# A decoder layer step on one core: weight splits moved and halved, an earlier search, last copies given to ScalarE, and the second norm's squares summed by GpSimd

## The chip, the core and the metric

The kernel runs on one NeuronCore of a Trainium2 chip (trn2), in one launch. The metric is device time in microseconds (us) of that core. TensorE (PE) does the matrix products, VectorE (DVE), ScalarE (ACT) and GpSimd (POOL) the elementwise work, and SyncE (SP) issues most transfers. Each engine runs its own queue in order and the queues meet through semaphores.

## What is computed

```python
def layer_back(x, oa, ob, mods, w_out, norm2_g, w_gate_up, w_down):
    x = x + g1 * (o @ w_out)                       # o: both mixers' heads, 1056 x 1024
    xn = rms_norm(x, norm2_g) * (1 + sc2) + sh2    # the second norm
    gate, up = jnp.split(xn @ w_gate_up, 2, axis=-1)
    return x + g2 * ((jax.nn.silu(gate) * up) @ w_down)

# ahead of it, for 1024 prompt tokens and 8 x 4 sample tokens:
mod = silu(c) @ w_ada + b_ada                      # 6 x 1024 columns
qa, ka, va, qb, kb, vb, iq, ik, iw = split((rms_norm(x) * (1 + sc1) + sh1) @ w_in)
qa, ka, qb, kb = rope(rms_norm(each, per head))    # va, vb: neither
I[t, s] = sum_h iw[t, h] * relu(iq[t, h] . ik[s])  # indexer
sel = top_k(causal I, 256)                         # the keys that each query of mixer B may see
```

Mixer A is a dilated window attention, mixer B an attention over the selected keys. All data is float32. Nearly every product is made of three products of rounded parts (high x high, high x low, low x high), so each weight and each activation is first split into a high part (rounded copy, on ScalarE) and a low part (original minus high, on GpSimd or VectorE).

## The kernel before

The program is a row of blocks: `front` (first norm, projections, indexer, search for the top 256), `attention`, `sample_attention`, `back` (output projection, second norm, feed-forward part). At the end of a block the engines meet, and GpSimd's first instruction of the next block starts after the last engine has finished.

**The late part of `front`.** After the indexer there are 9 chunks of 256 columns of `w_in` (`LATE`: qa, qa, ka, ka, kv, qb, qb, va, va), here called chunks 0 to 8. A chunk has 9 units, t = 0 to 8, one per 128 tokens (t = 8 is the 32 sample tokens), so there are 81 units; after each of chunks 0 to 7 come two chunks of `w_ada` (L586) and their small transposes (L597). The work of a unit is spread over the engines:

- TensorE: 24 products of the unit (L641) into one of four banks. The bank is free when ScalarE has read the unit four before.
- ScalarE: copy to `ubuf` (L852, a ring of 4 that is free when the unit four before has been stored), squares per head (L856), the root of the unit before (L833), and `tally_wide` (L969), a part of the search. At t = `SPLIT_AT` = 4 it also rounds the next chunk's weights (`whi`, L828), and at t = 7 it issues the load of the chunk after next, for which it waits until `wlo` of the next chunk is done.
- VectorE: first some steps of the search, then `scale(u - 1)` (L1427, L1430), the division of the unit before by its root.
- GpSimd: `rotate` (L1058 to L1075), gains and rotary. At t = 4, after the rotation of that unit, it makes the low part of the next chunk's weights in one instruction (`wlo`, L1034, 128 x 2048). TensorE can't start the next chunk without it.
- SyncE: stores the unit.

The va chunks (7 and 8) are neither normed nor rotated: there VectorE has only the search, GpSimd only the split. The **search** finds each query's 256th score bit by bit: 80 steps, of which 9 open it (causal mask, counts, signs, orientation), 62 are a `count` (L1344) and a `decide` (L1351 to L1357) for each of 31 bits, and the last 9 make thresholds and the masks of seven tiles (`select`, L1390 to L1405). ScalarE counts two of the seven tiles in `tally_wide`, and `decide` waits for it. The steps are dealt out evenly over 73 slots, the first at unit 3, ahead of `scale`.

In the last chunk TensorE turns the first attention head's operands round (`turn_first_head`, L660: query, key high, key low, in two halves each) after units 6, 7 and 8. The first half is copied out by ScalarE (L1004), the second by VectorE (L1447), which does so after all search steps. Each turn waits until the copies of the turn before are done.

**The start of `back`.** The output projection has 8 tiles d of 128 outputs, each in three thirds of 352 tokens: 3 x 24 products per tile (L2374). VectorE adds the residual (L2595 to L2603), ScalarE squares (`sq`, L2498), and TensorE sums the squares over the partitions with a product with ones (L2358): three per tile, 24 in all, accumulated in three banks. `sums(d - 1)` stands after tile d's thirds, `sums(7)` at the very end. `sq` of a tile waits for the sums of the tile before. Behind them come the root (L2501), VectorE's reciprocal and scaling (L2610, L2626), and the feed-forward part (L2395, L2411), which takes the rest of the time. GpSimd makes the low parts of `w_out` (L2542) and of the first gate weights (L2546) meanwhile.

## Time and profile before

| | us |
|---|---|
| median of 3 runs | 1804.33 (1802.76 to 1805.11) |
| the profiled execution | 1800.94 |
| its span, first to last instruction | 1799.4 |

| engine | busy us | share |
|---|---|---|
| TensorE | 1616.9 | 90% |
| VectorE | 883.5 | 49% |
| ScalarE | 679.6 | 38% |
| GpSimd | 571.3 | 32% |

The shares are means over stages with different limits. The late part of `front` runs from 218.6 to 521.9 us, `back` from about 880 us to the end. The granted TensorE clock is 0.957 of full speed over the span. Line numbers are those of the kernel before.

### The profile page before, as it was taken

To read this page: it belongs to the slowest core of one execution; us is meant where nothing else is said; L and a number is where in the kernel's file an instruction comes from. 1 tells how busy PE (TensorE), PEld (TensorE's weight loads), DVE (VectorE), ACT (ScalarE), POOL (GpSimd) and SP (SyncE) were. 2 spreads that over 40 slices of the span, in tenths; PEclk is the share of its full clock that TensorE was granted. 3 is DMA by queue.
4 is the path that set the end of the run, shared out by engine and by line. 5 is a ranking of instruction groups with operands and counts; after the bars stand their busy time and mean duration, and the time that the engine had idled before them with its cause. 6 is when DMAs were issued, how large, how long until landed. Compare 5 with 4: busy or idle time off the path is not lost.

```text
span 1799.4 us, 29717 instructions
## 1 busy us (share of the span) xinstructions
PE 1616.9 (90%) x10786; PEld 1516.5 (84%) x10786; DVE 883.5 (49%) x1998; ACT 679.6 (38%) x1777; POOL 571.3 (32%) x715
## 2 busy tenths in 40 slices
PE   4696899898958888887699799999999999999998
PEld 3594688898947777775499699999999999999998
DVE  1904888889958888885511721312312303303214
ACT  4414647677327778773311511111021021121111
POOL 2344165657234334302112142232142232232310
PEclk7798999999979999998799899999999999999999
DMA  7700033433432212004620131011111111111002
GB/s 252 259 25 6 24 100 103 162 120 109 146 123 68 90 36 90 7 6 151 218 76 13 47 94 48 24 57 37 46 47 47 47 47 47 47 47 35 12 1 97
DMA packets 138046, 135.30 MB, mean 75 GB/s; under 512 B 7230, under 2 KB 126958, under 8 KB 137303
## 3 DMA queue, kind: packets, MB, share of 16 engines
q1 hardware_dynamic: 111190, 106.43, 18.6%
q10 hardware_dynamic: 25104, 24.64, 4.2%
q0 software_dynamic: 1648, 2.89, 0.5%
q8 instruction: 59, 0.97, 0.2%
q14 instruction: 45, 0.36, 0.1%
HBM read 115.29 MB, written 27.04 MB: 79 GB/s over the span
## 4 chain that ended last, share of the span: by engine, by line
PE 48%; DVE 2%; ACT 1%; DMA 1%; issue 0%; SPq 0%; DVEq 0%; ACTq 0%
PE bank L2395 28%; PE wide L2411 14%; PE bank L2374 5%; PE wide L2358 1%; DVE xn L2626 0%; DVE alo L2636 0%; DVE rstd L2610 0%; DMA out_y_p<-yn 0%; DMA ow<-in_w_out 0%; ACT ahi L2511 0%; DVE yn L2680 0%; ACT gwh L2469 0%; PE bank L2435 0%; ACT L2483 0%; ACT L2501 0%
## 5 line engine op out<-in xcount | busy, mean ns | idle before, releaser
L2647 DVE TENSOR_TENSOR hf<-bank,sg 128x352 f32<-128x352 f32 x66 | 34.6, 525 | 464.6 <-PE bank L2395 455.4
L2556 POOL TENSOR_TENSOR hlo<-hf,hhi 128x352 fp32r<-128x352 f32 x66 | 62.7, 951 | 504.8 <-ACT hhi L2485 504.8
L2395 PE MATMUL bank<-ahi,gwh 128*128 128x352 f32 x1056 | 196.4, 328 | 11.2 <-DVE hf L2647 6.6
L2660 DVE SCALAR_TENSOR_TENSOR x<-wide,modT,x 128x352 f32<-128x352 f32 (+1 forms) x264 | 151.2, 573 | 97.0 <-PE wide L2411 97.0
L2395 PE MATMUL bank<-ahi,gwl 128*128 128x352 f32 x1056 | 194.2, 326 | 0.0
L2395 PE MATMUL bank<-alo,gwh 128*128 128x352 f32 x1056 | 192.3, 324 | 2.0 <-DVE alo L2636 2.0
L2395 PEld LDWEIGHTS bank<-ahi,gwh 128*128 128x128 f32 x1056 | 176.4, 190 | 14.0 <-DVE hf L2647 6.9
L2395 PEld LDWEIGHTS bank<-alo,gwh 128*128 128x128 f32 x1056 | 174.5, 189 | 2.7 <-DVE alo L2636 2.7
L2395 PEld LDWEIGHTS bank<-ahi,gwl 128*128 128x128 f32 x1056 | 176.6, 191 | 0.0
L2411 PE MATMUL wide<-hlo,dwh 128*128 128x352 f32 x528 | 171.3, 325 | 0.0
L2411 PE MATMUL wide<-hhi,dwl 128*128 128x352 f32 x528 | 170.4, 323 | 0.0
L2411 PE MATMUL wide<-hhi,dwh 128*128 128x352 f32 x528 | 170.0, 322 | 0.0
L2483 ACT ACTIVATE sg<-bank 128x352 f32<-128x352 f32 x66 | 30.7, 465 | 356.5 <-PE bank L2395 356.5
L2485 ACT ACTIVATE hhi<-hf 128x352 fp32r<-128x352 f32 x66 | 32.9, 499 | 256.2 <-DVE hf L2647 256.2
L2546 POOL TENSOR_TENSOR gwl<-gw,gwh 128x2048 fp32r<-128x2048 f32 x22 | 103.0, 4683 | 73.0 <-ACT gwh L2469 73.0
L1778 PE MATMUL bank<-ident,prob 128*128 128x128 f32 x576 | 97.0, 279 | 17.9 <-DVE pL L1918 16.8
L1918 DVE TENSOR_TENSOR pL<-bank,pH 128x512 fp32r<-128x512 f32 (+1 forms) x192 | 101.2, 551 | 13.8 <-ACT pH L1865 12.2
L1344 DVE TENSOR_SCALAR_CACHE_REDUCE junk<-sig,cand 128x384 uint8<-128x384 f32 (+4 forms) x155 | 106.3, 743 | 0.1
L1890 ACT ACTIVATE prob<-smx,nmax 128x128 f32<-128x128 f32 (+7 forms) x128 | 98.7, 771 | 10.3 <-DVE nmax L1948 9.6
L1865 ACT ACTIVATE pH<-bank 128x512 fp32r<-128x512 f32 (+1 forms) x192 | 90.4, 486 | 25.4 <-PE bank L1778 24.5
L2411 PEld LDWEIGHTS wide<-hhi,dwh 128*128 128x128 f32 x528 | 100.0, 189 | 0.0
L2411 PEld LDWEIGHTS wide<-hhi,dwl 128*128 128x128 f32 x528 | 99.2, 188 | 0.0
(347 smaller groups left out, 3454.7 us busy)
## 6 DMA issues: line engine op xcount, KB each, us to landing
gw<-in_w_gate_up SPq DMA_DIRECT2D x44, 512.0 KB, 5.1
raw<-in_w_ada ACTq DMA_DIRECT2D x14, 1024.0 KB, 9.4
dw<-in_w_down SPq DMA_DIRECT2D x22, 512.0 KB, 3.6
raw<-in_w_ada SPq DMA_DIRECT2D x10, 1024.0 KB, 7.4
raw<-in_w_in ACTq DMA_DIRECT2D x8, 1024.0 KB, 6.3
scr_x<-xT SPq DMA_DIRECT2D x1, 4224.0 KB, 18.1
xnat<-in_x_prompt SPq DMA_DIRECT2D x8, 512.0 KB, 5.4
scr_q<-ubuf SPq DMA_DIRECT2D x32, 128.0 KB, 1.8
```

The source lines that it names most:

```text
L1344: link(v.tensor_scalar(junk[0:r, joff[a]:joff[a] + w], sig[0:r, o:o + w], cand[0:r, a:a + 1].bitcast(F32), 0.0, ALU.is_ge, ALU.add, accum_ ...
L1778: mm = pe.transpose(dst[:, (j - 4 * b) * P:(j - 4 * b + 1) * P], prob[:, a % RING, j * P:(j + 1) * P], ident[:])
L1865: act.activation(pH[g][:, 4 * b:4 * b + nb, i % 4, :], src[:, 0:nb * P].rearrange("p (j n) -> p j n", n=P), ACT.Copy).then_inc(act_out, 1)
L1890: act.activation(prob[:, m % RING, 0:L], smx[:, m % 2, 0:L], ACT.Exp, scale=-1.0, bias=nmax[:, m % 4:m % 4 + 1], accum_out=rowsum[:, m // ...
L1918: v.tensor_tensor(pL[g][:, 4 * b:4 * b + nb, i % 4, :], src[:, 0:nb * P].rearrange("p (j n) -> p j n", n=P), pH[g][:, 4 * b:4 * b + nb, i ...
L2374: mm = pe.matmul(pb[u % 4][:, 0:THIRD], a[:, d % 2, k, :], b[:, k, third(th)], start=(p == 0 and k == 0), stop=(p == 2 and k == KD - 1))
L2395: mm = pe.matmul(pb[2 * s + side][:, 0:THIRD], a[r][:, k, side, :], b[:, k, third(th)], start=(p == 0 and k == 0), stop=(p == 2 and k == K ...
L2411: mm = pe.matmul(pb[4 + u % 4][:, 0:THIRD], a[:, r, d * P:(d + 1) * P], b[:, r, third(th)], start=(r == 0 and p == 0), stop=(r == 1 and p ...
L2546: pool.tensor_tensor(gwl[r][:], gw[r][:], gwh[r][:].bitcast(F32), ALU.subtract).then_inc(gw_lo, 1)
L2556: pool.tensor_tensor(hlo[:, r, third(th)], hf[:, (3 * r + th) % 2, :], hhi[:, r, third(th)].bitcast(F32), ALU.subtract).then_inc(h_lo, 1)
L2647: v.tensor_tensor(hf[:, s, :], pb[2 * s + 1][:, 0:THIRD], sg[:, s, :], ALU.mult).then_inc(h_mul, 1)
L2660: ins = v.scalar_tensor_tensor(out=x1[:, d, cols], in0=src[:, 0:n], scalar=modT[:, 40 + d, 0:1], in1=x1[:, d, cols], op0=ALU.mult, op1=ALU ...
```

## The change

1. **Splits.** `SPLIT_AT` goes from 4 to 2. ScalarE rounds the next chunk's weights at t = 2. GpSimd makes the low part in two instructions of 128 x 1024, after the rotations of t = 2 and of t = 3; only the second gives the signal.
2. **Search.** It starts at unit 1 and not at unit 3; the work that waits for the sample tokens' scores (`sample_row`, with their first count and two fillings of the mask) becomes a step of its own, the fifth. So 81 steps are dealt out over 75 slots.
3. **Last copies.** ScalarE copies both halves of each turn of the first head; VectorE's three copies go.
4. **Second norm.** The squares of tile 0 go to a new tile `sqsum`, GpSimd adds those of tiles 1 to 6 to it (18 additions, 128 x 352), and TensorE makes three products with ones on `sqsum`, ahead of the last third of tile 7, and three on tile 7's own squares at the end. `sq` of tile d now waits for the addition of tile d - 1.

```diff
-    NSLOT = 9 * (NTILE + 1) - 5 - 3
-    OPENING = 9
+    SEARCH_FROM = 1
+    NSLOT = 9 * (NTILE + 1) - 5 - 1
+    OPENING = 10
...
-        tallies_after.setdefault(slot_of(OPENING - 1 + 2 * q) + 4, []).append(q)
+        tallies_after.setdefault(slot_of(OPENING - 1 + 2 * q) + SEARCH_FROM + 1, []).append(q)
...
-    SPLIT_AT = 4
+    SPLIT_AT = 2
...
-                            act.wait_ge(S["filled"], 2 * y + 1)
-                            act.activation((S["qS"], S["kH"], S["kL"])[y][0][:, 0:512], bank[2][:],
-                                           ACT.Copy).then_inc(S["act_out"], 1)
+                            for half, out in enumerate((S["act_out"], S["dve_out"])):
+                                act.wait_ge(S["filled"], 2 * y + half + 1)
+                                act.activation((S["qS"], S["kH"], S["kL"])[y][0][:, 512 * half:512 * half + 512],
+                                               bank[2 + half][:], ACT.Copy).then_inc(out, 1)
...
+            def split_half(n, half):
+                c = proj_no[n]
+                k = slice(4 * half, 4 * half + 4)
+                pool.wait_ge(whi_done, c + 1)
+                low = pool.tensor_tensor(wlo[:, c % 2, k, :], raw[:, n % 3, k, :],
+                                         whi[:, c % 2, k, :].bitcast(F32), ALU.subtract)
+                if half == 1:
+                    low.then_inc(wlo_done, 1)
...
-                    if t == SPLIT_AT and q + 1 < len(ns):
-                        split_w(ns[q + 1])
+                    if t in (SPLIT_AT, SPLIT_AT + 1) and q + 1 < len(ns):
+                        split_half(ns[q + 1], t - SPLIT_AT)
...
+                link(v.tensor_scalar(mask_b[:, moff[0]:moff[0] + P], causal[:], 1.0, None, ALU.mult))
+                link(v.memset(mask_b[:, moff[1]:moff[1] + P], 0.0))
+                link(v.tensor_scalar(mask_b[:, moff[1] + P:moff[1] + 2 * P], causal[:], 1.0, None, ALU.mult))
+                v.wait_ge(ix_acc, 49)
+                count_positive(6, 7)
...
-                v.wait_ge(ix_acc, 49)
+                v.wait_ge(ix_acc, 48)
...
-                      lambda: count_positive(5, 7), signs, lambda: orient(0, 2), lambda: orient(2, 4),
+                      lambda: count_positive(5, 6), sample_row, signs, lambda: orient(0, 2), lambda: orient(2, 4),
...
-                        if u - NIDX == AFTER_SAMPLE:
-                            sample_row()
-                        if u - NIDX >= AFTER_SAMPLE:
-                            search(u - NIDX - AFTER_SAMPLE)
+                        if u - NIDX >= SEARCH_FROM:
+                            search(u - NIDX - SEARCH_FROM)
...
-            for y in range(3):
-                v.wait_ge(S["filled"], 2 * y + 2)
-                v.tensor_copy((S["qS"], S["kH"], S["kL"])[y][0][:, 512:1024], bank[3][:]
-                              ).then_inc(S["dve_out"], 1)
...
-            def sums(d):
+            def sums(last):
                 for th in range(3):
-                    pe.wait_ge(sq_done, 3 * d + th + 1)
-                    pe.matmul(pb[4 + th][:, 0:THIRD], ones[:], sq[:, th, :], start=(d == 0),
-                              stop=(d == KD - 1)).then_inc(ssq, 1)
+                    if last:
+                        pe.wait_ge(sq_done, 3 * (KD - 1) + th + 1)
+                    else:
+                        pe.wait_ge(sq_sum, 3 * (KD - 3) + th + 1)
+                    mm = pe.matmul(pb[4 + th][:, 0:THIRD], ones[:], (sq if last else sqsum)[:, th, :],
+                                   start=not last, stop=last)
+                    if last:
+                        mm.then_inc(ssq, 1)
...
-                if d:
-                    sums(d - 1)
-            sums(KD - 1)
+                    if u == 3 * KD - 2:
+                        sums(False)
+            sums(True)
...
-                    if m >= 3:
-                        act.wait_ge(ssq, m - 2)
-                    act.activation(sq[:, th, :], x1[:, d, third(th)], ACT.Square).then_inc(sq_done, 1)
+                    if d >= 2:
+                        act.wait_ge(sq_sum, 3 * (d - 2) + th + 1)
+                    act.activation((sq if d else sqsum)[:, th, :], x1[:, d, third(th)], ACT.Square).then_inc(sq_done, 1)
...
+            def add_squares(d):
+                for th in range(3):
+                    pool.wait_ge(sq_done, 3 * d + th + 1)
+                    pool.tensor_tensor(sqsum[:, th, :], sqsum[:, th, :], sq[:, th, :], ALU.add).then_inc(sq_sum, 1)
+
             for d in range(KD):
                 split_out(d)
+                if d >= 3:
+                    add_squares(d - 2)
                 if d == 6:
                     split_gate_up(0, 0)
+            add_squares(KD - 2)
```

GpSimd's queue in a late chunk before: the rotation of t = 4 (L1058 to L1075), the low part of the next chunk's weights (L1034), and the rotation of t = 5.

```order
L1071 TENSOR_TENSOR ropea<-ubuf,rope 128x64
L1072 TENSOR_TENSOR ropeb<-ubuf,rope 128x4x8
L1073 TENSOR_TENSOR ropeb<-ubuf,rope 128x4x8
L1075 TENSOR_TENSOR ubuf<-ropea,ropeb 128x4x16
L1034 TENSOR_TENSOR wlo<-raw,whi 128x2048
L1058 TENSOR_TENSOR ubuf<-ubuf,gains 128x256
L1071 TENSOR_TENSOR ropea<-ubuf,rope 128x64
```

The same queue now, from the rotation of t = 2 (gains are L1068, the halves L1042).

```order
L1083 TENSOR_TENSOR ropeb<-ubuf,rope 128x4x8
L1085 TENSOR_TENSOR ubuf<-ropea,ropeb 128x4x16
L1042 TENSOR_TENSOR wlo<-raw,whi 128x1024
L1068 TENSOR_TENSOR ubuf<-ubuf,gains 128x256
L1081 TENSOR_TENSOR ropea<-ubuf,rope 128x64
L1082 TENSOR_TENSOR ropeb<-ubuf,rope 128x4x8
L1083 TENSOR_TENSOR ropeb<-ubuf,rope 128x4x8
L1085 TENSOR_TENSOR ubuf<-ropea,ropeb 128x4x16
L1042 TENSOR_TENSOR wlo<-raw,whi 128x1024
L1068 TENSOR_TENSOR ubuf<-ubuf,gains 128x256
```

The low part is complete one rotation sooner, and one more rotation lies between its halves than within the single instruction.

VectorE's queue at the last division (L1427, L1430) of a normed unit, u = 62, before: a whole `count` (L1344) and `decide` (L1351 on) stand behind it, then the last `count`.

```order
L1427 RECIPROCAL rs<-sd 128x4
L1430 TENSOR_TENSOR ubuf<-ubuf,rs 128x256
L1344 TENSOR_SCALAR junk,cnt<-sig,cand 128x384
L1344 TENSOR_SCALAR junk,cnt<-sig,cand 128x512
L1344 TENSOR_SCALAR junk,cnt<-sig,cand 128x640
L1344 TENSOR_SCALAR junk,cnt<-sig,cand 128x768
L1344 TENSOR_SCALAR junk,cnt<-sig,cand 32x288
L1351 TENSOR_TENSOR nok<-cnt,kc 128x7
L1353 SCALAR_TENSOR_TENSOR cand<-nok,cand 128x7
L1357 TENSOR_SCALAR cand<-cand 128x7
L1344 TENSOR_SCALAR junk,cnt<-sig,cand 128x384
```

And now (L1439, L1442 are the division, L1356 `count`, L1363 on `decide`).

```order
L1439 RECIPROCAL rs<-sd 128x4
L1442 TENSOR_TENSOR ubuf<-ubuf,rs 128x256
L1363 TENSOR_TENSOR nok<-cnt,kc 128x7
L1365 SCALAR_TENSOR_TENSOR cand<-nok,cand 128x7
L1369 TENSOR_SCALAR cand<-cand 128x7
L1356 TENSOR_SCALAR junk,cnt<-sig,cand 128x384
L1356 TENSOR_SCALAR junk,cnt<-sig,cand 128x512
L1356 TENSOR_SCALAR junk,cnt<-sig,cand 128x640
L1356 TENSOR_SCALAR junk,cnt<-sig,cand 128x768
L1356 TENSOR_SCALAR junk,cnt<-sig,cand 32x288
L1363 TENSOR_TENSOR nok<-cnt,kc 128x7
```

One `count` of the two has moved ahead of the last division.

TensorE's queue at the end of the output projection before: the last tile's nine groups (L2374) stand between `sums(5)` and the products of `sums(6)` and `sums(7)` (L2358).

```order
L2374 MATMUL bank<-alo,owh 128x352 x8
L2358 MATMUL wide<-sq_13620,ones 128x352 x3
L2374 MATMUL bank<-ahi,owh 128x352 x8
L2374 MATMUL bank<-ahi,owl 128x352 x8
L2374 MATMUL bank<-alo,owh 128x352 x8
L2374 MATMUL bank<-ahi,owh 128x352 x8
L2374 MATMUL bank<-ahi,owl 128x352 x8
L2374 MATMUL bank<-alo,owh 128x352 x8
L2374 MATMUL bank<-ahi,owh 128x352 x8
L2374 MATMUL bank<-ahi,owl 128x352 x8
L2374 MATMUL bank<-alo,owh 128x352 x8
L2358 MATMUL wide<-sq_13620,ones 128x352 x6
```

And now (L2387 the projection, L2369 the products with ones, L2408 the feed-forward part).

```order
L2387 MATMUL bank<-ahi,owh 128x352 x8
L2387 MATMUL bank<-ahi,owl 128x352 x8
L2387 MATMUL bank<-alo,owh 128x352 x8
L2369 MATMUL wide<-sqsum,ones 128x352 x3
L2387 MATMUL bank<-ahi,owh 128x352 x8
L2387 MATMUL bank<-ahi,owl 128x352 x8
L2387 MATMUL bank<-alo,owh 128x352 x8
L2369 MATMUL wide<-sq_13638,ones 128x352 x3
L2408 MATMUL bank<-ahi,gwh_13646 128x352 x8
```

No product with ones is left between the tiles ahead of these; three stand ahead of the last third and three behind it.

## Rows read from the trace of the kernel before

**Rows 1.** Windows, chunks 1 to 6: length; PE, PEld, DVE, ACT, POOL busy; clock; DMA; GB/s

```profile
250.71:447.24 196.53, 178.57 (x1541) 171.38 (x1537) 167.96 (x484) 139.44 (x647) 122.30 (x271) 0.97 0.39 128
```

**Rows 2.** TensorE's timeline in chunk 8: start, us, what, [idle before]

```profile
475.92 1.93 PE L586 MATMUL bank<-raw,cT 128*32 128x256 f32 x32
477.79 1.22 PE L641 MATMUL bank<-whi,xhi 128*128 128x256 f32 x8
...
496.03 1.12 PE L641 MATMUL wide<-whi,xhi 128*128 128x256 f32 x8
...
498.92 1.03 PE L660 MATMUL bank<-ident,qst 128*128 128x128 f32 x8
```

**Rows 3.** TensorE's timeline, late part: three waits

```profile
249.71 1.07 PE L586 MATMUL bank<-raw,cT 128*32 128x256 f32 x16 [1.37 <-ACT modn L809]
...
318.85 2.05 PE L641 MATMUL wide<-whi,xhi 128*128 128x256 f32 x8 [4.67 <-issue]
...
447.24 1.19 PE L641 MATMUL wide<-whi,xhi 128*128 128x256 f32 x8 [3.14 <-issue]
```

**Rows 4.** Timelines of GpSimd and ScalarE at the end of chunk 6

```profile
442.62 4.52 POOL L1034 TENSOR_TENSOR wlo<-raw,whi 128x2048 fp32r<-128x2048 f32 x1
...
447.99 0.39 ACT L852 ACTIVATE ubuf<-wide 128x256 f32<-128x256 f32 x1 [3.94 <-POOL wlo L1034]
```

**Rows 5.** VectorE's timeline: the same division beside the split and after it

```profile
443.70 3.71 DVE L1430 TENSOR_TENSOR ubuf<-ubuf,rs 128x256 f32<-128x256 f32 x1
...
448.70 0.43 DVE L1430 TENSOR_TENSOR ubuf<-ubuf,rs 128x256 f32<-128x256 f32 x1
```

**Rows 6.** Waits view, late part: engine <- releaser, total us, times, longest

```profile
DVE rs L1427 <- ACT sd L833: 27.8, 16, 5.8
```

**Rows 7.** VectorE's timeline, first late units

```profile
227.29 0.18 DVE L1427 RECIPROCAL rs<-sd 128x4 f32<-128x4 f32 x1 [5.84 <-ACT sd L833]
```

**Rows 8.** VectorE's timeline, from the last normed unit to the block's end

```profile
457.03 0.61 DVE L1344 TENSOR_SCALAR_CACHE_REDUCE junk<-sig,cand 128x384 uint8<-128x384 f32 x1
...
460.57 0.17 DVE L1351 TENSOR_TENSOR nok<-cnt,kc 128x7 uint32<-128x7 f32 x1
...
464.73 0.17 DVE L1351 TENSOR_TENSOR nok<-cnt,kc 128x7 uint32<-128x7 f32 x1
...
512.48 0.69 DVE L1447 CAST qS<-bank 128x512 fp32r<-128x512 f32 x1
...
519.25 0.69 DVE L1447 CAST kL<-bank 128x512 fp32r<-128x512 f32 x1 [4.17 <-PE bank L660]
```

**Rows 9.** Timelines of TensorE and GpSimd at the block's end

```profile
502.65 0.60 PE L660 MATMUL bank<-ident,kst 128*128 128x128 f32 x4
513.23 1.12 PE L660 MATMUL bank<-ident,kst 128*128 128x128 f32 x4 [9.98 <-DVE qS L1447]
...
521.92 0.20 POOL L1682 MEMSET pH<- 128x128 f32 x1 [21.80 <-POOLq L474]
```

**Rows 10.** The chain that ended last, in order of time, end of the output projection

```profile
980.24 1.77 PE wide L2358 x6
982.02 11.64 PE bank L2374 x72
993.66 1.79 PE wide L2358 x6
...
995.53 0.50 ACT sq L2498
...
996.04 1.28 ACT L2501
```

**Rows 11.** Page: GpSimd on 128 x 352; timelines: its split, VectorE's last residual

```profile
L2556 POOL TENSOR_TENSOR hlo<-hf,hhi 128x352 fp32r<-128x352 f32 x66 | 62.7, 951 | 504.8 <-ACT hhi L2485 504.8
956.82 2.42 POOL L2542 TENSOR_TENSOR owl<-ow,owh 128x1024 fp32r<-128x1024 f32 x1 [10.94 <-ACT owh L2456]
...
994.38 0.19 DVE L2603 TENSOR_TENSOR x<-x,otmp 128x32 f32<-128x32 f32 x1
```

More of the change, by code:

```diff
@@ L333, in front @@
              "ada4", "pages0", "ada5", "ada6", "pages1", "ada7"]
-    AFTER_SAMPLE = 3
     x_bank = [(bank[2], bank[3]), (wide[0][:, 0:512], wide[0][:, 512:1024])]
@@ L2219, in back @@
     sq = T.at("sq2", [P, 3, THIRD], F32, T.end)
-    hlo = T.at("hlo", [P, 2, TOK], F32R, T.end - 4 * 3 * THIRD)
+    sqsum = T.at("sqsum", [P, 3, THIRD], F32, T.end)
+    hlo = T.at("hlo", [P, 2, TOK], F32R, T.end - 8 * 3 * THIRD)
     assert T.end <= PERS_END, T.end
@@ L2264, in back @@
     sq_done = sem("b_sq")
+    sq_sum = sem("b_sq_sum")
     ssq = sem("b_ssq")
```

5 lines of the change are left out of this document (1 added, 4 removed).

## The prediction

> **What bounds the kernel now.** I read the windows view by stage first, since a share over the whole span says little here; then TensorE's timeline for its idle times, the other engines' timelines at those moments, and the chain that ended last for the part behind the output projection.
>
> In the late part of `front`, chunks 1 to 6 with their adaLN products take 196.53 us, 32.76 each [rows 1]. What they would take with TensorE never idle is read in chunk 8: two adaLN products 1.87 (475.92 to 477.79), seven units with two small transposes 21.13 (477.79 to 498.92), two more units of 2.88 (the pitch 496.03 to 498.92) [rows 2], together 28.76. So 24.0 us of the 196.5 are TensorE's idle time and the slower products after it (granted clock 0.97 in this stretch). Each of these chunks begins with a wait, the longest 4.67 us [rows 3]. The view names no releaser ("issue"), but the end of `wlo` does: at chunk 7 GpSimd's split ends at 447.14 and TensorE starts at 447.24 [rows 3, 4]. ScalarE waits for the same split, 3.94 us at 447.99, since its load at t = 7 does [rows 4]. VectorE is not the limit of that stretch by its work: 168.0 of 196.5 us busy, 28.0 per chunk [rows 1], with what the split costs it inside: the division takes 3.71 us beside the split and 0.43 after it [rows 5]. Over the late part it waits 27.8 us for ScalarE's roots [rows 6]. This is one loop: the split stands behind the rotation of t = 4, that behind VectorE, that behind ScalarE, that behind the split of the chunk before.
>
> At the block's end TensorE waits 9.98 us, from 503.25 to 513.23, for VectorE's first copy, which VectorE reaches only at 512.48, when the search is done [rows 8, 9]. Its last copy ends at 519.94, and the next block starts at 521.92 [rows 8, 9].
>
> The output projection is TensorE without a gap; three products with ones cost 1.77 us, and 72 others 11.64 [rows 10]. The feed-forward part behind it is TensorE too, and the change doesn't touch it.
>
> **The change part by part.**
>
> *Splits and search, chunks 0 to 6.* The split is complete one rotation sooner (one unit, 2.9 to 3.3 us) and half of it is already done then (4.52 / 2 = 2.3) [rows 4]; together 5.2 to 5.6 us sooner, which is more than the longest wait of 4.67 [rows 3]. With the wait goes ScalarE's, 3.94, and so most of VectorE's for roots. What is late next? VectorE: 28.0 busy per chunk. It does 81 steps in 75 slots and not 80 in 73, 1.4% less per unit. Its loss beside the split is 3.71 - 0.43 = 3.3 us now; a piece of 2.3 us can hold it for 2.3 at the most, and where a `count` of 3.54 us (457.03 to 460.57) [rows 8] stands in between for nothing. I take 1.3 for the two pieces, so about 26 us, under TensorE's 28.76. The search also starts earlier: VectorE is idle for 5.84 us in front of its first division [rows 7], and two opening steps fit there. Bounds: 24.0 plus the 1.37 that TensorE waits for ScalarE between the two adaLN products after chunk 0 [rows 3], 25.4 us, if nothing is left of the idle time; 10 if VectorE stays within 2 us of TensorE's present lag in every chunk. The split of t = 3 still delays the rotation of t = 4 behind it and ScalarE's rounding stands two units earlier in its queue, so I leave 0.8 us per chunk: **20 us** gained.
>
> *The rounding at t = 2* needs the raw weights two units sooner. Their load is issued by ScalarE at t = 7 of the chunk before, then four units and two adaLN products ahead (4 x 2.88 + 1.87 = 13.4 us [rows 2], 19.2 now), which costs nothing if they land in that time; I take nothing.
>
> *Block end.* From the start of chunk 7 to the next block it is 521.92 - 447.24 = 74.7 us now. TensorE's new path: 28.76 for chunk 7; in chunk 8 21.13, then four half turns of about 0.4 between units, two units of 2.9, and the last turn 0.8, some 29.3; then two copies of 0.69 at the most (VectorE's price) [rows 8]. That is 59.4. VectorE's: the last `decide` that waits for ScalarE's count (464.73) starts the tail to 512.48, 47.75 us [rows 8]. In the new order that count stands in unit 65, whose products end three units behind the start of chunk 7, 8.6 us without the small transposes, so not before 8.6 + 47.75 = 56.4. If VectorE lags as now (457.03 is 9.8 behind 447.24), it has one `count` less in front of it, so 9.8 + 0.6 for the other `decide` + 3.54 + 47.75 = 61.7. The later of the two engines counts: 59.4 to 61.7. Then the 1.98 from 519.94 to 521.92: 61.4 to 63.7. Gain 11.0 to 13.3, **12 us**. The copies on ScalarE are hidden by its idle time; what covers them is TensorE's next unit, and only the last two show. TensorE no longer waits for VectorE there, but the block does.
>
> *Second norm.* 24 products with ones become 6. Up to the last product of the projection six `sums` of 1.77 go and one comes: 5 x 1.77 = 8.85 us [rows 10]. Behind it the last square starts at 995.53 now, held by `sums(6)` until 995.45; it will start when VectorE's residual is done, 994.38 + 0.19 = 994.57 [rows 10, 11]: 0.9 sooner. The table load of 1.28 and the root follow as before. The three last products, 0.6 each, are hidden behind square and table load, the first two at least. Together **9.8 us**. The 18 additions are new on GpSimd. A bound from its 128 x 352 row is 951 ns, 2.9 us per tile; with 2.42 for the weights' low part that is 5.3 of a tile's 11.64 us, and at the tile with the gate weights' low part twice that width, 4.6 more, 9.9 [rows 10, 11]. So the additions fit, and the squares, which wait for them, have a third of 3.9 us in hand. If an addition took twice as long, 8.1 plus 4.6 in one tile would just pass its length and be caught up in the next. Below nothing: none. Range 8.5 to 10.6 (all 18 products at 0.59).
>
> VectorE's stretched division shows that an instruction with two SBUF operands stands still while GpSimd works: 3.71 against 0.43 us [rows 5]. By the Trainium skill, SBUF — State Buffer, Who interferes with whom, a VectorE instruction with two SBUF inputs contends with a GpSimd instruction that reads SBUF, and whichever issued second is blocked until the first ends. By that rule, the trace agrees, and two pieces can block twice, which speaks against halving; the rival "VectorE" below is what that would give, and the forecast is what the row and the place of `count` give. The ones products are 0.59 us for 352 columns against 0.16 of the rounded kind (1.77 / 3, 11.64 / 72) [rows 10]. The Trainium skill, FP8 and Floating Point Precision, TensorE Precision Notes, has true FP32 at 4 passes; by it 18 products fewer would be 11.6 us, by the row 10.6, and the row is taken.
>
> **Sum.** 20 + 12 + 9.8 = 41.8 us, off the profiled execution's 1800.94: 1759.1. The median is 3.4 us higher (1804.33), so I predict 1762.5, say 1762.
>
> **Rivals.**
>
> *VectorE becomes the bound.* Each piece blocks a division or a `decide` for its 2.3 us, so the loss is 4.6 per chunk and not 3.3; with 28.0 busy, 1.3 more blocked, and 1.1 between instructions (28.6 idle less 27.8 - 5.84 of waits, over 6 [rows 1, 6, 7]) that is 30.4, and chunks 1 to 6 gain 6 x (32.76 - 30.4) = 14; the lag stays, so the end gains 11: 35 in all, 1769. For it: VectorE has only some 2 us of slack per chunk. Against it: `count` needs no second operand and fills most of its time. 20%.
>
> *The store ring.* The split no longer waits, but `ubuf` does: each rotation of t = 3 and t = 4 stands behind a piece, the store is late, ScalarE waits, and TensorE stalls within a chunk. If that takes back 2.5 us per chunk, 6 and the end 11 remain, with 9.8: 27, 1777. 10%.
>
> *Slower than before.* The raw weights land after ScalarE asks for them at t = 2. It stands in front of the roots and of `tally_wide`, so the whole loop stops for the excess. The transfer has 13.4 us. Each us beyond them costs 7 us over seven chunks, so 42 us are eaten up when it takes 13.4 + 6 = 19.4 us. 1800 to 1820. Against it: TensorE never waits for these weights now, only for the split [rows 3, 4]. 2%.
>
> *No change:* the loop's bound lies elsewhere and only the norm gains, while the block end waits for something else: 1794, still faster by 0.5%; or not even the norm gains, and the time is that of before. 2% and 1%.
>
> **How the numbers follow.** The forecast's own cases, 1754 to 1768, have 62%, below 1754 (all idle time gone and more) 3%. 62 + 20 + most of the ring's 10 lie between 1754 and 1778, which leaves out 3 + 2 + 3 and some of the ring's: range 1754 to 1778. A difference of 0.2%, 3.6 us, is about what a measurement of this kernel can tell from none. Faster by more: 0.97; within: 0.01; slower: 0.02.
>
> **What would show it.** Right: chunk pitch 29 to 30 us; no TensorE wait over 1.5 us at a chunk's start; two `wlo` rows of 2.3 per chunk; divisions beside them under 2.7; TensorE's wait of 9.98 gone; from chunk 7's start to the next block 61 to 64 us; projection tiles 11.64 apart, one 1.77 ahead of the last third; additions of about 0.95. Wrong: VectorE without idle time in chunks 1 to 6 (first rival); ScalarE waiting for stores and TensorE stalling inside chunks (second); ScalarE's rounding behind a load (third).

## The result, and the profile after

The changed kernel takes 1794.2 us (median of 5 runs, 1792.48 to 1795.5) against 1804.33 (5 runs, 1800.72 to 1805.11). The ratio over all runs is 0.9954, 95% interval 0.9943 to 0.9965. It is faster by half a per cent, 8 us by this ratio and 10 by the medians, where 42 were forecast. Its profiled execution has a span of 1790.9 us, 8.5 less than before. Line numbers below are those of the kernel named; in the changed one the products are L641 as before, the adaLN transposes L597, ScalarE's adaLN copies `modn` L809, the division L1442, the low part L1042, the products with ones L2369, the output projection L2387.

| stretch of the profiled execution | before | after | change | forecast |
|---|---|---|---|---|
| first late product to chunk 7 (218.59 to 447.24; 218.81 to 454.78) | 228.65 | 235.97 | +7.3 | -20 |
| chunk 7 to the next block (to 521.92; to 524.85) | 74.68 | 70.07 | -4.6 | -12 |
| next block to output projection (to 887.54; to 888.82) | 365.62 | 363.97 | -1.7 | 0 |
| output projection to the second norm's reciprocal (to 997.93; to 988.89) | 110.39 | 100.07 | -10.3 | -9.8 |

The rest, before and behind, differs by 0.8 us. So the norm came as worked out, and the stretch that should have given most became slower. Windows of the changed kernel, columns as in [rows 1]: chunks 1 to 6, chunk 7, chunk 8 to the next block.

```profile
253.97:454.78 200.81, 185.41 (x1540) 178.04 (x1536) 153.77 (x478) 141.21 (x647) 120.21 (x273) 0.93 0.38 120
454.78:491.96 37.18, 31.59 (x261) 30.33 (x257) 26.86 (x72) 14.66 (x40) 11.52 (x22) 0.91 0.37 122
491.96:524.85 32.89, 29.64 (x252) 29.40 (x248) 29.28 (x40) 9.37 (x22) 4.29 (x3) 0.98 0.27 82
```

Two things stand in the first row beside [rows 1]. TensorE's idle time did fall, from 196.53 - 178.57 = 18.0 us to 200.81 - 185.41 = 15.4. But the same products took 6.8 us longer (178.57 to 185.41), at a granted clock of 0.93 and not 0.97. VectorE was busy for 14 us less, 153.77, and so idle for 47: it is not the bound, and the first rival is out. The waits view of the late part (engine, line <- releaser: us in total, times, longest) names the new place:

```profile
PE wide L597 <- ACT modn L809: 21.0, 6, 5.6
PE bank L586 <- ACT modn L809: 3.5, 1, 3.5
...
ACT ubuf L852 <- DMA scr_q<-ubuf: 23.2, 6, 6.7
ACT ubuf L852 <- DMA out_win_k_p<-ubuf: 13.9, 5, 4.9
ACT ubuf L852 <- DMA out_v_p<-ubuf: 7.4, 3, 4.1
...
DVE rs L1439 <- ACT sd L833: 38.1, 21, 3.5
DVE nok L1363 <- ACT tally L969: 19.6, 14, 4.6
```

No wait of TensorE for `wlo` is left. In its place TensorE stops inside six chunks, ahead of the adaLN transposes, for ScalarE's adaLN copies, 24.5 us with the one at an adaLN product; and ScalarE waits 44.5 us for stores, 38.2 before. One of these stops in order of time, from the timelines of GpSimd, SyncE, ScalarE and TensorE around the start of chunk 2 (284.33):

```profile
278.95 2.42 POOL L1042 TENSOR_TENSOR wlo<-raw,whi 128x1024 fp32r<-128x1024 f32 x1
281.31 0.75 POOL L1068 TENSOR_TENSOR ubuf<-ubuf,gains 128x256 f32<-128x256 f32 x1
...
283.14 0.33 POOL L1085 TENSOR_TENSOR ubuf<-ropea,ropeb 128x64 f32<-128x64 f32 x1
...
283.50 0.32 SPq L520 DMA_DIRECT2D scr_q<-ubuf  x1
...
288.41 0.39 ACT L852 ACTIVATE ubuf<-bank 128x256 f32<-128x256 f32 x1 [6.23 <-DMA scr_q<-ubuf]
...
289.58 1.06 ACT L969 ACTIVATE tally<-sig,cand 128x896 bf16<-128x896 f32 x1
...
291.74 0.67 ACT L809 ACTIVATE modn<-bank 128x256 f32<-128x256 f32 x2
...
292.19 1.02 PE L597 MATMUL wide<-modsel,modn 128*128 128x9 f32 x4 [4.72 <-ACT modn L809]
293.06 2.05 PE L641 MATMUL wide<-whi,xhi 128*128 128x256 f32 x8
294.91 1.91 PE L641 MATMUL wide<-wlo,xhi 128*128 128x256 f32 x8
296.62 1.91 PE L641 MATMUL wide<-whi,xlo 128*128 128x256 f32 x8
```

GpSimd's second piece stands ahead of the rotation of t = 4 (281.31 to 283.46); then its store goes out. ScalarE's copy of t = 8 needs that slot of the ring of 4, and it is the instruction ahead of the adaLN copies: it waits 6.23 us, then come its squares, a tally, and only then `modn`. TensorE, which needs `modn` one unit into the chunk, stops for 4.72 us and does the next unit's products at 2.05, 1.91 and 1.91 us for eight, where [rows 2] have 1.22 and 1.12. The window of these products has a granted clock of 0.50, the lower of its two levels (1.2 GHz):

```profile
293.06:298.33 5.27, 5.27 (x26) 5.27 (x27) 3.95 (x12) 0.86 (x8) 1.77 (x5) 0.50 0.79 253
```

From 284.33 to 320.92 this chunk takes 36.59 us; one without any stop takes 28.84 (shown below, e4). So a stop of 4.72 us costs 7.75.

Waits for stores are not new. In the kernel before the long ones came one copy later, at t = 0 of the next chunk, behind the adaLN copies (at 285.42 there), where no stop of TensorE follows from them. ScalarE's timeline of the kernel before, chunk 2:

```profile
291.87 0.38 ACT L852 ACTIVATE ubuf<-wide 128x256 f32<-128x256 f32 x1 [5.77 <-DMA scr_q<-ubuf]
```

Of the store itself, the view of DMA issues in 281 to 282 and in 283.4 to 283.6 (KB each, us from issue to landing):

```profile
raw<-in_w_in ACTq DMA_DIRECT2D x1, 1024.0 KB, 5.2
...
scr_q<-ubuf SPq DMA_DIRECT2D x1, 128.0 KB, 4.8
```

The store needs 4.8 us, where the median of the 32 stores to `scr_q` is 1.8. Two us ahead of it ScalarE, which no longer waits for the split there, had issued its 1 MB load at t = 7 (281.45). The DMA view by queue (packets, MB, share of 16 engines), q10 being that of the loads and q1 that of the stores, in 283.5 to 285.5 and in 285.5 to 286.8:

```profile
q10 hardware_dynamic: 742, 0.76, 107.7%
...
q1 hardware_dynamic: 270, 0.25, 55.5%
q10 hardware_dynamic: 129, 0.12, 27.5%
```

In the first 2 us after its issue the store moves nothing; its packets come as the load's end. In e16 below, with no load beside it, they begin within 1 us of the issue.

At the block's end, TensorE's last turn, ScalarE's copies, VectorE's last mask, SyncE's last stores and the next block's first instruction:

```profile
520.56 1.04 PE L660 MATMUL bank<-ident,lst 128*128 128x128 f32 x8
...
521.20 1.09 ACT L1005 ACTIVATE kL<-bank 128x512 fp32r<-128x512 f32 x2
...
521.78 0.30 DVE L1417 TENSOR_SCALAR mask_sb<-sig 32x288 f32<-32x288 f32 x1
...
521.17 3.17 SPq L520 DMA_DIRECT2D out_win_v_s<-ubuf  x8
...
524.85 0.20 POOL L1688 MEMSET pH<- 128x128 f32 x1 [12.06 <-POOLq L474]
```

The 9.98 us of [rows 9] are gone, and chunk 8 to the next block took 32.89 us (44.13 before). Chunk 7 took 37.18 (30.55 before), with the longest stop, 5.59 us at 463.51, inside. The chain at the second norm, which answers to [rows 10]:

```profile
888.82 91.06 PE bank L2387 x552
979.88 1.77 PE wide L2369 x6
981.66 3.90 PE bank L2387 x24
...
986.49 0.50 ACT sq L2511
...
987.00 1.28 ACT L2514
...
988.89 2.36 DVE rstd L2631
```

From 888.82 to the last product at 985.56 it is 96.74 us; before, 887.54 to 993.66, 106.12: 9.4 gained, and 0.9 behind it. GpSimd's 18 additions took what was thought:

```profile
L2579 POOL TENSOR_TENSOR sqsum<-sqsum,sq x18: 936/948/971, 918.8 to 973.6; 128x352 f32<-128x352 f32 x18
```

### The profile page after: what moved, and what is told of

Same layout as the page of the kernel before. It is cut to its first block, busy times and chain, and to the rows that moved or that the text cites. A ratio compares the mean times of both kernels' runs of the same rounds, so it can differ in the third digit from the quotient of the medians.

```text
span 1790.9 us, 29669 instructions
## 1 busy us (share of the span) xinstructions
PE 1612.7 (90%) x10750; PEld 1515.3 (85%) x10750; DVE 868.3 (48%) x1995; ACT 684.2 (38%) x1780; POOL 587.3 (33%) x741
## 4 chain that ended last, share of the span: by engine, by line
PE 48%; DVE 2%; DMA 1%; ACT 1%; POOL 0%; issue 0%; DVEq 0%; SPq 0%
PE bank L2408 28%; PE wide L2424 14%; PE bank L2387 5%; DVE xn L2647 0%; DVE alo L2657 0%; DMA out_y_p<-yn 0%; DVE rstd L2631 0%; DMA ow<-in_w_out 0%; ACT ahi L2524 0%; POOL owl L2555 0%; DVE yn L2701 0%; ACT gwh L2482 0%; PE wide L2369 0%; PE bank L2448 0%; ACT L2496 0%; ACT L2514 0%
## 5 line engine op out<-in xcount | busy, mean ns | idle before, releaser
L2408 PE MATMUL bank<-ahi,gwh 128*128 128x352 f32 x1056 | 196.3, 328 | 11.5 <-DVE hf L2668 6.6
L2408 PE MATMUL bank<-alo,gwh 128*128 128x352 f32 x1056 | 192.1, 324 | 2.3 <-DVE alo L2657 2.3
L2408 PE MATMUL bank<-ahi,gwl 128*128 128x352 f32 x1056 | 193.2, 325 | 0.0
L2408 PEld LDWEIGHTS bank<-ahi,gwh 128*128 128x128 f32 x1056 | 176.3, 190 | 14.3 <-DVE hf L2668 6.9
L2408 PEld LDWEIGHTS bank<-alo,gwh 128*128 128x128 f32 x1056 | 174.2, 189 | 2.9 <-DVE alo L2657 2.9
L2408 PEld LDWEIGHTS bank<-ahi,gwl 128*128 128x128 f32 x1056 | 175.9, 190 | 0.0
L1356 DVE TENSOR_SCALAR_CACHE_REDUCE junk<-sig,cand 128x384 uint8<-128x384 f32 (+4 forms) x155 | 106.3, 743 | 0.1
L1896 ACT ACTIVATE prob<-smx,nmax 128x128 f32<-128x128 f32 (+7 forms) x128 | 99.0, 773 | 10.3 <-DVE nmax L1954 9.6
L2424 PEld LDWEIGHTS wide<-hlo,dwh 128*128 128x128 f32 x528 | 99.2, 188 | 0.0
```

What stands on the lines that cost most here:

```text
L1356: link(v.tensor_scalar(junk[0:r, joff[a]:joff[a] + w], sig[0:r, o:o + w], cand[0:r, a:a + 1].bitcast(F32), 0.0, ALU.is_ge, ALU.add, accum_ ...
L1896: act.activation(prob[:, m % RING, 0:L], smx[:, m % 2, 0:L], ACT.Exp, scale=-1.0, bias=nmax[:, m % 4:m % 4 + 1], accum_out=rowsum[:, m // ...
L2408: mm = pe.matmul(pb[2 * s + side][:, 0:THIRD], a[r][:, k, side, :], b[:, k, third(th)], start=(p == 0 and k == 0), stop=(p == 2 and k == K ...
L2424: mm = pe.matmul(pb[4 + u % 4][:, 0:THIRD], a[:, r, d * P:(d + 1) * P], b[:, r, third(th)], start=(r == 0 and p == 0), stop=(r == 1 and p ...
```

## The experiments

Theory A: GpSimd's pieces ahead of the rotation of t = 4 make that unit's store late; ScalarE stands at t = 8 for it, ahead of the adaLN copies, and TensorE stops there. Theory B: it is the earlier search. All ratios are to the kernel before, run beside it; "chunks 1 to 6" is always from chunk 1's first product to chunk 7's, and "stops", in the text, is the sum of TensorE's waits for `modn` in the late part (24.5 us in the changed kernel).

| run | time, us | ratio [95%] | chunks 1 to 6 | chunk 7 to next block |
|---|---|---|---|---|
| before | 1804.3 | 1 | 196.5 | 74.7 |
| changed | 1794.2 | 0.9954 [0.9943, 0.9965] | 200.8 | 70.1 |
| e1 norm only | 1791.7 | 0.9942 [0.9921, 0.9962] | 198.9 | 75.6 |
| e9 norm, last copies | 1783.4 | 0.9896 [0.9872, 0.9919] | 196.6 | 65.6 |
| e2 changed, split back | 1785.0 | 0.9908 [0.9886, 0.9930] | 198.3 | 66.7 |
| e3 changed, search back | 1799.4 | 0.9981 [0.9969, 0.9994] | 204.2 | 69.9 |
| e4 changed, adaLN copies first | 1775.0 | 0.9845 [0.9825, 0.9865] | 189.6 | 67.1 |
| e5 changed, small pieces | 1766.8 | 0.9817 [0.9798, 0.9836] | 178.2 | 69.3 |
| e6 changed, pieces after t = 4, 5 | 1788.3 | 0.9919 [0.9899, 0.9939] | 199.2 | 64.5 |
| e7 e4, split back | 1785.5 | 0.9918 [0.9902, 0.9935] | 199.0 | 65.2 |
| e8 e1, adaLN copies first | 1794.9 | 0.9954 [0.9939, 0.9969] | 202.0 | 74.4 |
| e13 changed, one piece after t = 2 | 1783.1 | 0.9891 [0.9873, 0.9909] | 190.6 | 69.0 |
| e16 changed, load at t = 8 | 1773.6 | 0.9842 [0.9817, 0.9867] | 185.8 | 67.6 |

The last two columns are of one profile each. e1 has the `front` of the kernel before and differs from it by 2.4 and 0.9 us there, so differences of 2 to 3 us in these columns say nothing. The expectations of e2 and e4 put the changed kernel's chunks 1 to 6 at 205.4 us; from first product to first product it is 200.8.

### The parts one by one

**e1: the norm alone**, the change's `back` with the `front` of before.

> The kernel before with the change of the second norm alone (squares summed over the tiles by GpSimd, two products with ones per third). By the prediction's term for the norm: 9.8 us off the kernel before, so 1794 to 1795 us, ratio 0.9946; the late part of the front is that of before to within 1 us. If the gain of 10 us seen behind the output projection's start in the changed kernel is bought elsewhere (GpSimd late for the gate weights), less than 7 us come.

0.9942, so the norm is worth 10.5 us of 1804 (7 to 14 by the interval); the median of 1791.7 is 2 us under the range expected. In its profile the stretch from output projection to reciprocal is 99.99 us (887.74 to 987.73), 10.4 less than before. Nothing is bought elsewhere.

**e9: the norm and the last copies.** In the kernel before, ScalarE copies out both halves of each turn; VectorE's copies go.

```diff
-                            act.wait_ge(S["filled"], 2 * y + 1)
-                            act.activation((S["qS"], S["kH"], S["kL"])[y][0][:, 0:512], bank[2][:],
-                                           ACT.Copy).then_inc(S["act_out"], 1)
+                            for half, out in enumerate((S["act_out"], S["dve_out"])):
+                                act.wait_ge(S["filled"], 2 * y + half + 1)
...
```

> The kernel before with the second norm's change and the last copies on ScalarE alone; split and search as before. This prices the block end by itself. If what TensorE and the next block wait for is only VectorE's copies: TensorE's wait of 9.98 us goes, the next block starts about 1 us behind VectorE's last mask instead of 9.4 us behind it, 8 us off the 1791.7 of the norm alone, 1782 to 1786. As the prediction's 12 us were for this and the earlier search together, the search's part is then what remains: little. If the earlier search carries it: under 4 us here, 1788 or above.

8.3 us more than e1, and the stretch from chunk 7 to the next block falls from 75.6 to 65.6. Timelines of VectorE and GpSimd: the block starts 0.5 us behind the end of the last mask.

```profile
512.91 0.30 DVE L1406 TENSOR_SCALAR mask_sb<-sig 32x288 f32<-32x288 f32 x1
...
513.70 0.20 POOL L1679 MEMSET pH<- 128x128 f32 x1 [12.81 <-POOLq L474]
```

**e2: the split back** to one instruction after t = 4; **e3: the search back**.

```diff
-    SPLIT_AT = 2
+    SPLIT_AT = 4
...
-                    if t in (SPLIT_AT, SPLIT_AT + 1) and q + 1 < len(ns):
-                        split_half(ns[q + 1], t - SPLIT_AT)
+                    if t == SPLIT_AT and q + 1 < len(ns):
+                        split_w(ns[q + 1])
```

> The changed kernel with the late weights' low part again as one GpSimd instruction after t = 4 and ScalarE's rounding at t = 4; search, last copies and norm stay as changed. Theory A (the two pieces delay the rotation and store of t = 4, ScalarE waits at t = 8 for that store ahead of its adaLN copies, TensorE stops at the adaLN turn): the stops inside chunks go, those at chunk starts for the low part come back, chunks 1 to 6 take about the 195 us of before (205.4 in the changed kernel), and the time is 1780 to 1787. Theory B (it is the earlier search, which puts other work ahead of the divisions and tallies): the chunks stay at 205 and the time at 1792 or above.

> The changed kernel with the search as in the kernel before (sample row three units into the late part, 80 steps in 73 slots, tallies at their old distance); the split in two pieces at t = 2 and 3, last copies and norm stay as changed. Theory A (store of t = 4): chunks 1 to 6 keep their 203 to 207 us and ScalarE's wait at t = 8 of 4 to 6 us stays; 1790 to 1797. Theory B (the search): chunks 1 to 6 fall under 190 us and the time is 1780 or less.

With the old split the time is 1785.0: the new split costs 9 us. Putting the search back makes it worse, 1799.4 (above theory A's range too), so theory B is out. Against e9, which is e2 without the earlier search, that search brings nothing that can be told (0.9908 against 0.9896); beside the new split it brings 5 us.

### What the new split runs into

**e4: one order on ScalarE.** Nothing is removed; the two adaLN copies and their loads go ahead of unit t = 8.

```diff
...
                         u = c * (NTILE + 1) + t
+                        if t == NTILE:
+                            evacs(n + 1)
                         unit(u)
...
```

> The changed kernel with one order changed on ScalarE: the copies of the two adaLN results that follow a chunk (and the two loads behind them) stand ahead of the copy of unit t = 8, not behind it. Nothing gets less work. Theory A: ScalarE still waits 4 to 6 us for the store of t = 4 at t = 8, but TensorE's 24.5 us of waits for the adaLN copies go, and with them the slower products behind them; chunks 1 to 6 take 172 to 185 us instead of 205.4, and the time is 1765 to 1780. Theory B: the adaLN copies only show a lag of ScalarE that has its cause in the search; TensorE's wait moves to another place and less than 4 us are gained, 1790 or above. Between: part of it comes back as waits for the store further on.

19 us under the changed kernel. ScalarE waits as long for stores, 46.5 us in all, but TensorE's stops fall from 24.5 to 1.3 us. Chunks 1 to 6 stay above what I expected (172 to 185), since TensorE again waits for `wlo` at chunk starts, 7.8 us. Its chunk 2 has no stop at all, and is the price of a chunk (window):

```profile
285.92:314.76 28.84, 28.84 (x261) 27.78 (x257) 23.35 (x71) 22.72 (x113) 19.49 (x42) 1.00 0.39 127
```

Here VectorE ends the block: its last mask is done at 507.60, the next block starts at 508.53, while TensorE's last turn was done at 500.4.

**e7 and e8: the same order without the new split** (e2 and e1 with it).

> The adaLN copies ahead of unit t = 8 on ScalarE, as in e4, and the split again as one instruction after t = 4. Theory A: here the low part itself is late and ScalarE stands at its load at t = 7, ahead of the adaLN copies in either order; the new order brings under 4 us over the 1785.0 of the same kernel without it, so 1781 to 1786, and over 5 us worse than e4 (1775.0). If the adaLN order alone made e4 fast, it comes to 1775 too.

> The kernel before with the second norm's change and the adaLN copies ahead of unit t = 8 on ScalarE; split, search and last copies as before. Theory A: under 4 us off the 1791.7 of the norm alone, 1788 to 1792. If the adaLN order alone made e4 fast: 1775 to 1782.

Both gain nothing over their own base (0.9918 against 0.9908, 0.9954 against 0.9942; e8 is even 3 us above the range expected). There ScalarE is held by `wlo` at its load at t = 7, ahead of the adaLN copies in either order. So the order costs nothing while the old wait stands.

**e5: pieces a quarter as wide.** Each piece computes one of its four slices, and TensorE's products read that slice four times: the kernel leaves out three quarters of the low part, so its results are not those of the layer.

```diff
+                            kb = 4 * (k // 4) if p == 1 and u >= NIDX else k
+                            mm = pe.matmul(dst, a[:, k, t * P:(t + 1) * P], b[:, s, kb, 0:w],
...
-                k = slice(4 * half, 4 * half + 4)
+                k = slice(4 * half, 4 * half + 1)
```

> The changed kernel with the two GpSimd pieces a quarter as wide (one of four K slices of each half is computed; the products take that slice four times, so three quarters of the low part are left out), some 0.65 us each in place of 2.4. Count, order and waits of all else stay. Theory A (the length of the pieces ahead of the rotation of t = 4 makes its store late): that store comes 3.5 us sooner, ScalarE's waits at t = 8 fall from 4 to 6.7 us to 0.5 to 3, TensorE's stops at the adaLN turn (24.5 us) to under 8, chunks 1 to 6 take 175 to 188 us, the time 1770 to 1784. Theory C (the store and its landing, or the moved rounding on ScalarE, are late for another reason): the waits at t = 8 stay over 3.5 us in most chunks, and the time at 1788 or above.

1766.8, 3 us under the range expected; stops 9.2 us, where under 8 were expected. Chunks 1 to 6 (window):

```profile
250.58:428.77 178.19, 175.35 (x1540) 168.38 (x1536) 146.08 (x472) 140.20 (x647) 100.00 (x273) 0.99 0.43 136
```

With 20 us less of GpSimd's work TensorE is idle for 2.8 us of the stretch, so GpSimd's time is a cause. Shorter pieces block VectorE less too, and e5 alone doesn't part the two; e4 and e16, which leave the pieces as they are, do. Nor do the waits at t = 8 go: over chunks 0 to 6 they sum to 17.4 us (33.7 in the changed kernel), the longest 5.1, where at most 3 were expected.

**e6: the pieces after t = 4 and 5**, so that none stands ahead of the rotation of t = 4.

```diff
-    SPLIT_AT = 2
+    SPLIT_AT = 4
```

> The changed kernel with the two pieces after the rotations of t = 4 and t = 5 and ScalarE's rounding at t = 4. Now no piece stands ahead of the rotation of t = 4. Theory A: TensorE's stops at the adaLN turn go (under 5 us in all), and the waits for the low part at a chunk's start come back, as long as in the kernel with one instruction after t = 4 or up to 2 us longer, so chunks 1 to 6 take 195 to 206 us and the time is 1783 to 1793. Theory C: stops at the adaLN turn stay over 15 us in all.

As theory A has it, stops are 4.9 us. In the waits view of its late part three short store waits are left, 2.8 us together, and `wlo` has taken the place of all others.

```profile
PE wide L641 <- issue: 13.5, 4, 4.1
PE bank L641 <- issue: 5.6, 2, 3.6
...
ACT ubuf L852 <- POOL wlo L1042: 34.5, 7, 6.5
```

**e16: the load one unit later**, behind ScalarE's copy of t = 8 and not ahead of it.

```diff
-    LOAD_AT = 7
+    LOAD_AT = 8
```

> The changed kernel with one line changed: ScalarE issues the load of the projection weights after unit t = 8, not after t = 7, and so behind its wait for the store of t = 4. If the load beside the store makes it land late (4.8 and 5.8 us instead of 1.8): ScalarE's waits at t = 8 shrink by 2.5 to 4 us in the chunks where it stands beside the load, TensorE's stops (24.5 us in all) fall under 13, chunks 1 to 6 take 182 to 194 us, the time 1774 to 1786. If only the two pieces count: the waits stay, 1790 to 1797.

One number, and 20 us less than the changed kernel (0.9842 against 0.9954), a little more than the best expected, though stops are 14.5 us and not under 13. The same place as above in its timelines:

```profile
276.91 2.41 POOL L1042 TENSOR_TENSOR wlo<-raw,whi 128x1024 fp32r<-128x1024 f32 x1
279.28 0.72 POOL L1068 TENSOR_TENSOR ubuf<-ubuf,gains 128x256 f32<-128x256 f32 x1
...
281.38 0.32 SPq L520 DMA_DIRECT2D scr_q<-ubuf  x1
...
283.25 0.39 ACT L852 ACTIVATE ubuf<-bank 128x256 f32<-128x256 f32 x1 [3.10 <-DMA scr_q<-ubuf]
```

and its DMA issues in 280.9 to 281.9:

```profile
scr_q<-ubuf SPq DMA_DIRECT2D x1, 128.0 KB, 1.8
```

From the start of the second piece to ScalarE's copy it is 283.25 - 276.91 = 6.3 us, and was 288.41 - 278.95 = 9.5. Piece and rotation are as long as they were; the 3 us between are the store's landing, 1.8 for 4.8. The rest of the late part has it too. Over chunks 0 to 6 ScalarE's waits at t = 8 fall from 33.7 to 15.7 us. Its waits for stores as a whole hardly fall, 40.3 us for 44.5, but the others stand at other units, most of them at t = 0, 1 and 2 behind the adaLN copies or at t = 6 and 7. TensorE's stops inside the chunks, 21.0 us in the changed kernel, are in the waits view of e16:

```profile
PE wide L597 <- ACT modn L809: 12.8, 6, 4.5
```

So theory A was half of it: the pieces make the store late, and the load, set free by the early split, holds it up further. ScalarE's rounding stays at t = 2 in e4, e5, e13 and e16, which are all 11 us or more faster than the changed kernel, so its place is not what costs the time.

**e13: one instruction after t = 2.**

```diff
-                    if t in (SPLIT_AT, SPLIT_AT + 1) and q + 1 < len(ns):
-                        split_half(ns[q + 1], t - SPLIT_AT)
+                    if t == SPLIT_AT and q + 1 < len(ns):
+                        split_w(ns[q + 1])
```

> The changed kernel with the low part as one instruction of 4.5 to 4.8 us after t = 2, not in two pieces after t = 2 and 3. Theory A (what counts is how much GpSimd work stands ahead of the store of t = 4): the same 4.8 us stand ahead of it, one rotation earlier; ScalarE's waits at t = 8 and TensorE's stops at the adaLN turn stay, a little shorter: 1786 to 1796. If the halving does the harm (two blocks of VectorE): the stops fall under 10 us in all and the time is 1782 or less.

1783.1, between the two cases: 11 us better than two pieces. ScalarE's waits for stores sum up to nearly the same (42.4 us), but the longest, 7.2, 5.2 and 5.1, now stand one unit earlier, at t = 7, and so ahead of the load, which they hold back; at t = 8 they sum to 4.6. At chunk 3, ScalarE's timeline of e13:

```profile
315.67 0.39 ACT L852 ACTIVATE ubuf<-bank 128x256 f32<-128x256 f32 x1 [5.09 <-DMA out_win_k_p<-ubuf]
316.25 0.37 ACTq L952 DMA_DIRECT2D raw<-in_w_in  x1
...
319.00 0.40 ACT L852 ACTIVATE ubuf<-wide 128x256 f32<-128x256 f32 x1
```

At t = 8 (319.00) it doesn't wait again, and the stops fall to 19.2 us, which is far from the under 10 that the second case asked for. How much of the 11 us that is, against the earlier place of the piece, no run tells.

### Is there a version that beats both?

All of these have e4's order.

> The order of e4 (adaLN copies ahead of unit t = 8), and the search's 81 steps in 71 slots in place of 75. In e4 the next block starts 0.9 us behind VectorE's last mask (507.60) while TensorE's last turn was done at 500.4, so VectorE is the end there. If VectorE has idle time for the denser search, its tail starts some 4 units x 5% sooner and the block up to 5 us: 1769 to 1774. If it has none to give, chunks lag by the same amount and nothing comes or it is slower: 1774 to 1779.

> The order of e4, with the second piece after the rotation of t = 4 in place of t = 3 (first piece after t = 2 still). By theory A the store of t = 4 comes 2.4 us sooner and ScalarE's wait at t = 8 shrinks by that; the low part is complete one rotation later than in e4, which then costs at the chunk's start. Gain of the first larger: 1768 to 1774; of the second larger: 1776 to 1783.

> The order of e4, with the pieces after the rotations of t = 1 and t = 3 and ScalarE's rounding at t = 1. By theory A one rotation stands between the pieces, GpSimd catches up, the store of t = 4 is a little sooner and the low part complete as in e4: 1769 to 1775. If ScalarE's rounding at t = 1 collides with the adaLN work of the chunk's start (copies, biases): 1776 or above. If the raw weights land after it: 1785 or above.

> The two edits that gained on e4's order together: pieces after t = 2 and t = 4, and 71 slots. If they act on different waits (store of t = 4; VectorE's tail): 1769 to 1772. If both only move the same lag of VectorE: 1772 to 1776.

> The order of e4 with the low part as one instruction after t = 3 (rounding at t = 3). Complete at about the moment of e4's second piece or one rotation later, 4.8 us ahead of the store of t = 4 without a rotation in between. Theory A with the adaLN copies safe ahead of t = 8: like e4 to within 4 us, 1772 to 1779. If two short pieces are worth something by themselves (VectorE blocked for 2.4 and not 4.5 us at a time): 1780 or above.

> The adaLN copies ahead of t = 8 and 71 slots as in e10 (1772.4), with the load of the projection weights after unit t = 8. Here two adaLN loads are issued ahead of unit t = 8 in any case, so the store of t = 4 finds loads beside it with or without this one: 1769 to 1776. If the one load less counts: 1762 to 1769.

> The adaLN copies ahead of t = 8 and the pieces after t = 2 and t = 4 as in e11 (1773.7), with the load of the projection weights after unit t = 8. The same two cases as for e17: 1770 to 1777, or 1763 to 1770 if the one load less counts.

| run | edit to e4 | time, us | ratio [95%] |
|---|---|---|---|
| e10 | 71 slots | 1772.4 | 0.9834 [0.9806, 0.9862] |
| e11 | pieces after t = 2, 4 | 1773.7 | 0.9843 [0.9818, 0.9868] |
| e12 | pieces after t = 1, 3 | 1776.9 | 0.9863 [0.9837, 0.9890] |
| e14 | 71 slots, pieces after t = 2, 4 | 1777.4 | 0.9871 [0.9849, 0.9893] |
| e15 | one piece after t = 3 | 1781.7 | 0.9893 [0.9877, 0.9910] |
| e17 | e10, load at t = 8 | 1774.5 | 0.9833 [0.9813, 0.9854] |
| e18 | e11, load at t = 8 | 1776.3 | 0.9847 [0.9830, 0.9863] |

Several versions are 1.6% faster than the kernel before and over 1% faster than the changed one; e4, e10, e11, e16, e17 and e18 can't be told apart. e12 took the slower of its two cases. e10 does end its block sooner, chunk 7 to next block in 63.0 us. e14 missed its range: the two edits together gain nothing over e4, and each alone gained less than can be told. e15 came out in the second of its cases: with the adaLN copies safe, one long piece after t = 3 is worse than two short ones after t = 2 and 3, while e13, its piece after t = 2, found the reverse without them. Whether to halve depends on what stands behind; the rule for it stays open. e17 and e18 came as expected: with the adaLN loads already ahead of t = 8, the one load less is worth nothing.

## Why the prediction was wrong, point by point

- **The split is complete sooner, and the wait for it goes.** Right. So does ScalarE's 3.94. VectorE's loss beside the pieces is small too: its longest division in chunks 0 to 7 is 2.4 us, where before it was 3.71 in the row used and 4.54 in chunk 0. By the Trainium skill, SBUF — State Buffer, Who interferes with whom, whichever issued second is blocked until the first ends. The trace agrees: beside pieces of 2.4 to 2.6 us no division takes more than 2.4.
- **What is late next: the step that failed.** I asked and answered "VectorE", by its busy time. It was the ring. I wrote that the split of t = 3 "still delays the rotation of t = 4" and priced this, with the moved rounding, at 0.8 us per chunk, since I charged it to the lag of a loop. Followed to its waiters it leads to the store, to ScalarE's copy of t = 8, and over that to the adaLN copies that stand behind it: 24.5 us of stops in place of the chunk starts' waits. The second rival had this mechanism, at 2.5 us taken back per chunk and 10%. It took back all 20 and 7 more, and its price lacked the next two points.
- **The load at t = 7.** I costed the moved rounding's load at nothing because it had time to land, which it had. But ScalarE's wait for the split had also held that load back. Freed, it runs beside the store that ends the wait: 4.8 us to land for 1.8, and 20 us of the time (e16). The Trainium skill, DMA: Bandwidth & Descriptors, Issuing engines are not separate DMA queues, has transfers of all issuing engines run on the same 16 DMA engines and interleave. The trace agrees that the store has no engines of its own: 4.8 us beside the load, 1.8 without. It does not show the two interleaved here, and the measurement decides: for 2 us the load's queue alone moved packets, and the 128 KB store landed some 1.6 us after the 1 MB load ahead of it (288.3 against 286.7).
- **What a stop costs.** I took idle time at its own length. In chunks 1 to 6 the idle time fell from 18.0 to 15.4 us and the products took 6.8 us longer; a stop of 4.72 cost 7.75. A stop of 2.37 at a chunk's start was followed before by eights of 1.34, 1.92 and 1.76; one of 2.65 inside a chunk is followed after by 2.05, 1.91 and 1.91. The short ones cost their length alone: behind 1.18 and 1.21 us before and 0.81 after, the eights took 1.19 to 1.20, 1.12 and 1.12.
- **Block end: 12 forecast, 4.6 came.** Its own mechanism held: the 9.98 are gone, and chunk 8 to the next block is 32.9 us, where 59.4 + 2.0 - 28.8 = 32.6 was worked out. Chunk 7 was forecast at 28.8 and took 37.2, by the stop of 5.59 inside it. Without that stop the last copies alone bring 10.0 us (e9 against e1), VectorE being the end, and the earlier search nothing. The 1.98 us I put between last copy and next block are SyncE's eight stores of the sample rows: their issuing ends at 524.34 and the block starts at 524.85; in the kernel before it is 521.42 and 521.92.
- **Second norm: 9.8 forecast, 10.3 in the profile**, additions of 0.948 us for 0.951. Right, and e1 has it alone.
- **VectorE as the bound, late raw weights, no change:** none of them. VectorE has 47 us idle, and no wait of ScalarE's rounding for a load stands in the waits view. That the end was near the 1794 of the last is chance: there the loop's bound should lie elsewhere, while here it was moved and made worse.
- **The range** ended at 1778 since I summed the ring's price as a share of the split's gain. Nothing in the profile kept it below that gain.

## What to carry to other kernels

When a wait is taken away, list all that the waiting instruction held back, transfers above all, and look for what each will now run beside. When work moves ahead of something on an in-order queue, follow the delayed result to its last waiter, and then read what stands behind that waiter on its own engine; where a copy that TensorE needs stands behind a wait for a ring, put it ahead. A stop of TensorE inside a stretch should be priced at more than its length, from a row where the trace has one.

## What was not expected of the hardware

A 128 KB store issued 2 us behind a 1 MB load needed 4.8 us to land, another, issued about 0.8 us behind a load of 6.8, 5.8 us, and the median store 1.7 or 1.8. For the first 2 us behind its issue the late store moved nothing, while the load's queue was busy. And the granted clock made a stretch with less idle time slower: 0.93 with 15.4 us idle, 0.97 with 18.0.
